# A streaming-encoder block on eight cores: the first loads, the projections and the attention in a new order

## Chip, cores, metric

The kernel runs on one Trainium2 chip, on all 8 cores, each with its own slice of the sequence and no exchange between them. The metric is the device time in microseconds of the slowest core.

## What is computed

One layer on 2048 frames of width 1024. 16 meta tokens stand ahead of the frames. After an RMSNorm one projection gives the inputs of two groups of heads: a sliding-window attention (8 query heads, 2 key heads, head size 64, chunks of 64, a sink for each head) and a gated linear attention (4 heads, key size 64, value size 128) whose state carries over all earlier chunks. Then the output projection, a residual, an RMSNorm, a SwiGLU FFN of width 2816, a residual and a last RMSNorm. Cut to what matters:

```
hn = rms_norm(h, norm1_w)
sq, sk, sv, gq, gk, gv, gg, glr = split(hn @ w_in)
swa_out = swa_sink_attention(sq, sk, sv, sinks, valid)
log_a = log_sigmoid(glr @ gla_gate_w2 + gla_gate_b) / 16
# S_c = diag(prod a) S_{c-1} + sum_j (prod of later a) k_j v_j^T;  o_t = q_t^T S_c
gla_out = rms_norm(chunk_causal_gla(gq, gk, gv, log_a, valid), gla_norm_w) * silu(gg)
h = h + concat(swa_out, gla_out) @ w_out
hn2 = rms_norm(h, norm2_w)
h = h + (silu(hn2 @ w_gate) * (hn2 @ w_up)) @ w_down
out = rms_norm(h, final_norm_w)
```

## The kernel before

**Tiles.** A core owns 2 tiles of 128 frames (t = 0, 1), reads an edge tile (the 64 frames ahead of its own and the meta tokens, n = 2, `EDGE`) and up to 14 prefix tiles (n = 3 to 16), all earlier frames. For the prefix it keeps no values: it sums decayed key times raw input over the prefix (`prefix_sum`) and projects the sum afterwards. Each input tile is loaded transposed (`xt`, for projections) and plain (`x`, for the squares of the norm and the prefix sum).

**Precision.** An operand of the large products is split in a high part (ScalarE, `split_hi`, L293; `split_xt_hi`, L399) and a remainder (VectorE, `split_lo`, L313; `split_xt_lo`, L406), and a product takes three passes of TensorE (`three_pass`, L329 to L333). The norm's factor is applied to results: `rstd` of a tile comes from `squares` (ScalarE, L386) and `norm1_rstd` (GpSimd, L393) and is multiplied in by `q_scale`, `kvg_scale` and `key_out`.

**Weights** come in units of 128 x 1024 f32 (512 KB), in the order of `UNITS`: four of q, four of kvg (keys, values, gated queries), three of kg (keys and gate rank, 272 columns for each slice of 128 inputs), then gg, gv, out and the FFN. A unit lands in one of `STAGE` = 3 buffers and is split into one of 4 slots. `load_unit` (L271) waits until the unit three before it is split: `sp.wait_ge(w_lo_ready, n - STAGE + 1)`. All loads are issued by SyncE in one hand-written order (L1212 to L1257).

**Order.** Every engine has its own list, written out by hand. TensorE runs three products on a memset tile (L1274), then all q units for tiles 0 and 1, then the kvg units for tiles 0, 1 and the edge, with the transposes of q (`q_transposes`) ahead of the last one; then the key projections of tile 0 (`keys_of`; `key_proj` does half of one), which wait in the program for the last kg unit and for `q_sb_out`; the transposes of keys, and attention in four steps s (`scores`, `row_max` on VectorE, `exps` on ScalarE, `prob_transposes`, `own_probs` and `prev_probs`, `weighted_values`, `attention_out`) between key projections of tiles 2 to 7, with the gate chain (`rank_transpose`, `logits`, `gates`, `log_decay`, `decay_sums`, `decay_carry`) among them. Then come the loop over 7 groups of two prefix tiles, the state, the output projection and the FFN.

## Time and profile before

| | |
|---|---|
| time, median of 3 runs | 423.62 us (423.35 to 424.1) |
| profiled execution, span of the slowest core | 425.1 us (core 0) |
| spans of the 8 cores | 416.1 to 425.1 us |
| TensorE matmul, busy | 406.2 us, 96% |
| VectorE, busy | 253.4 us, 60% |
| ScalarE, busy | 222.5 us, 52% |
| moved by DMA | 69.77 MB, mean 164 GB/s |

The span runs from the first to the last instruction of the slowest core; no time of its own is listed for the profiled execution beside this span. It is 1.5 us above the median of the runs. Times in the rows are microseconds from the start of the span; a matmul's shown duration overlaps the next one's, so a pace is read from the distance of two starts.

### The profile page before, as it was taken

Reading aid. Unit: us, or ns where it says so; the run is one execution under the profiler, and the core shown is the slowest. Engines: PE = TensorE matmul, PEld = TensorE weight load, DVE = VectorE, ACT = ScalarE, POOL = GpSimd, SP = SyncE. Lnnn points to the kernel's source line nnn. Section 1 sums busy time; section 2 is a strip of 40 time slices with the busy share of each in tenths; the row PEclk is TensorE's granted clock in tenths of the full one; section 3 lists DMA queues with packets and bytes.
Section 4 is the critical chain, followed back from the end, with each engine's and each line's share of the span. In section 5 each row is a group of like instructions: output and inputs, shape, how many; then the busy total and the mean of one; then the engine's idle time right before and its main releaser. Section 6 shows DMA issues by size and latency. Waiting matters only on the chain.

```text
span 425.1 us, 5959 instructions; the slowest of 8 cores (416.1 to 425.1 us)
## 1 busy us (share of the span) xinstructions
PE 406.2 (96%) x2299; PEld 343.4 (81%) x2299; DVE 253.4 (60%) x368; ACT 222.5 (52%) x347; POOL 25.2 (6%) x48
## 2 busy tenths in 40 slices
PE   5987899999989999999999999999999999999993
PEld 2876888889979988878888888888888888888982
DVE  3554668667867875565886757446445445545515
ACT  3565356667587763665545455434434433534403
POOL 0010001002111220020010000000000000000001
PEclk8899799999999999999999999999999999999998
DMA  6997902426545624042545677556555566555302
GB/s 149 283 299 178 338 10 100 150 100 197 146 152 200 195 75 176 16 166 81 164 124 186 167 240 223 173 195 202 176 187 191 187 198 194 161 199 194 94 0 99
DMA packets 20906, 69.77 MB, mean 164 GB/s; under 512 B 2704, under 2 KB 2960, under 8 KB 20880
## 3 DMA queue, kind: packets, MB, share of 16 engines
q1 hardware_dynamic: 20880, 69.41, 52.0%
q8 instruction: 18, 0.29, 0.3%
q14 instruction: 8, 0.07, 0.0%
HBM read 68.35 MB, written 1.05 MB: 163 GB/s over the span
## 4 chain that ended last, share of the span: by engine, by line
PE 84%; DMA 9%; DVE 2%; ACT 2%; issue 1%; SPq 0%; POOLq 0%; POOL 0%; DVEq 0%; ACTq 0%
PE bank L331 25%; PE bank L333 24%; PE bank L332 24%; DMA stage<-in_w 7%; DMA x_in<-in_x 1%; PE bank L1148 1%; PE bank L766 1%; DVE w_lo L325 1%; PE bank L764 1%; ACT w_hi L310 1%; PE bank L609 1%; PE bank L627 1%; PE bank L696 1%; PE bank L538 0%; PE bank L1095 0%
## 5 line engine op out<-in xcount | busy, mean ns | idle before, releaser
L323 DVE TENSOR_TENSOR w_lo<-stage,w_hi 128x1024 fp32r<-128x1024 f32 x48 | 58.8, 1224 | 49.5 <-ACT w_hi L308 49.3
L308 ACT ACTIVATE w_hi<-stage 128x1024 fp32r<-128x1024 f32 x48 | 51.0, 1062 | 62.6 <-PE bank L333 53.7
L331 PE MATMUL bank<-w_hi,xo_lo 128*128 128x512 f32 (+1 forms) x192 | 72.9, 380 | 4.5 <-DVE w_lo L325 4.5
L333 PE MATMUL bank<-w_hi,xo_hi 128*128 128x512 f32 (+1 forms) x192 | 71.6, 373 | 0.0
L332 PE MATMUL bank<-w_lo,xo_hi 128*128 128x512 f32 (+1 forms) x192 | 71.5, 372 | 0.0
L323 DVE TENSOR_TENSOR wkg_lo<-stage,wkg_hi 128x1024 fp32r<-128x1024 f32 x26 | 32.7, 1256 | 30.1 <-ACT wkg_hi L308 30.1
L331 PEld LDWEIGHTS bank<-w_hi,xo_lo 128*128 128x128 f32 x192 | 36.8, 192 | 12.5 <-issue 4.2
L333 PEld LDWEIGHTS bank<-w_hi,xo_hi 128*128 128x128 f32 x192 | 36.8, 191 | 6.4
L332 PEld LDWEIGHTS bank<-w_lo,xo_hi 128*128 128x128 f32 x192 | 36.9, 192 | 6.0
L308 ACT ACTIVATE wkg_hi<-stage 128x1024 fp32r<-128x1024 f32 x26 | 27.6, 1060 | 26.7 <-PE bank L333 24.0
L331 PE MATMUL bank<-wkg_hi,xo_lo 128*128 128x512 f32 (+1 forms) x96 | 36.7, 382 | 4.4 <-ACT q_sb L809 4.4
L331 PE MATMUL bank<-wkg_hi,xt_lo 128*128 128x272 f32 (+1 forms) x128 | 39.2, 306 | 0.0
L332 PE MATMUL bank<-wkg_lo,xt_hi 128*128 128x272 f32 (+1 forms) x128 | 38.6, 302 | 0.0
L333 PE MATMUL bank<-wkg_hi,xt_hi 128*128 128x272 f32 (+1 forms) x128 | 38.6, 302 | 0.0
L333 PE MATMUL bank<-wkg_hi,xo_hi 128*128 128x512 f32 (+1 forms) x96 | 35.9, 374 | 0.0
L332 PE MATMUL bank<-wkg_lo,xo_hi 128*128 128x512 f32 (+1 forms) x96 | 35.9, 374 | 0.0
L331 PE MATMUL bank<-w_hi,xt_lo 128*128 128x512 f32 (+1 forms) x88 | 32.7, 372 | 0.0
L333 PE MATMUL bank<-w_hi,xt_hi 128*128 128x512 f32 (+1 forms) x88 | 32.6, 370 | 0.0
L332 PE MATMUL bank<-w_lo,xt_hi 128*128 128x512 f32 (+1 forms) x88 | 32.5, 370 | 0.0
L325 DVE SCALAR_TENSOR_TENSOR w_lo<-stage,n,w_hi 128x512 fp32r<-128x512 f32 x32 | 22.6, 749 | 15.2 <-ACT w_hi L310 15.0
L310 ACT ACTIVATE w_hi<-stage,n 128x512 fp32r<-128x512 f32 x32 | 21.4, 715 | 9.8 <-DMA stage<-in_w 8.7
L331 PEld LDWEIGHTS bank<-wkg_hi,xt_lo 128*128 128x128 f32 x128 | 24.1, 188 | 1.6 <-issue 0.6
(202 smaller groups left out, 740.1 us busy)
## 6 DMA issues: line engine op xcount, KB each, us to landing
stage<-in_w SPq DMA_DIRECT2D x87, 512.0 KB, 4.5
x_in<-in_x SPq DMA_DIRECT2D x16, 512.0 KB, 4.3
xt_in<-in_xt SPq DMA_DIRECT2D x15, 512.0 KB, 4.9
stage<-in_w SPq DMA_DIRECT2D x6, 256.0 KB, 8.0
xt_in<-in_xt SPq DMA_DIRECT2D x4, 256.0 KB, 7.3
x_own<-in_x SPq DMA_DIRECT2D x2, 512.0 KB, 9.4
out<-x_own SPq DMA_DIRECT2D x4, 256.0 KB, 2.4
stage<-in_w SPq DMA_DIRECT2D x2, 408.0 KB, 6.1
```

The source lines that it names most:

```text
L308: ins = nc.scalar.activation(hi, stage[n % STAGE][:, c], ACT.Copy)
L310: ins = nc.scalar.activation(hi, stage[n % STAGE][:, c], ACT.Copy, scale=n1[:, k:k + 1])
L323: ins = nc.vector.tensor_tensor(lo, stage[n % STAGE][:, c], hi.bitcast(F32), ALU.subtract)
L325: ins = nc.vector.scalar_tensor_tensor(out=lo, in0=stage[n % STAGE][:, c], scalar=n1[:, k:k + 1], in1=hi.bitcast(F32), op0=ALU.mult, op1=A ...
L331: nc.tensor.matmul(o, a_l, b_h, start=first, stop=False)
L332: nc.tensor.matmul(o, a_h, b_l, start=False, stop=False)
L333: return nc.tensor.matmul(o, a_h, b_h, start=False, stop=last)
L609: nc.tensor.matmul(bank[:, B_DECAY, :], later, la[:], start=g == 0 and i == 0, stop=False, skip_group_check=True)
L627: nc.tensor.matmul(bank[:, B_DECAY, :], rest, la[:], start=False, stop=False, skip_group_check=True)
L696: ins = nc.tensor.matmul(o, q_sb[r, 2 * hs_ + j, c * CH:(c + 1) * CH], windows[r, c * PREV:c * PREV + WIN], start=c != 0, stop=True)
L764: ins = nc.tensor.matmul(o, pt_own[:, head, q], values[0:CH, c + 1, v], start=False, stop=True)
L766: nc.tensor.matmul(o, pt_prev[:, head, q], values[:, c, v], start=True, stop=False)
```

## The change

q and kvg units alternate, and TensorE uses each one for all its tiles as it comes (the first four in halves, `first_dense`, then `own_dense`). The first loads are cut: input tiles in pieces of 256 columns, the first four units in halves, and five of the pieces are issued by ScalarE on its own queue ahead of its table load. The transposed edge tile lands in a buffer of its own. `STAGE` is 6. The plain input tiles and the constants are loaded after the kg units, the constants in two parts, one of which (`carry_sb`) lies where `key_out` later writes. The key projections of tiles 0, 1 and half of the edge come ahead of the transposes of keys and q, and the rest of the attention stage has a new order on all four engines. `key_out` multiplies the keys of prefix and edge tiles by `rstd` a second time, in the same instruction (the raw input in the prefix sum lacks the factor). One more product runs ahead of the first unit.

From the list of SyncE on, lines that are only taken out are left out here (they stand in the kernel above), and the indentation is shortened.

```
-STAGE, RING, WIDE = 3, 4, 6
+STAGE, RING, WIDE = 6, 4, 6
+FIRST, HALVES = 2, 4
...
-    for g in ("q", "kvg"):
-        units += [(g, i, 2 * HALF, HALF, 2 * i) for i in range(4)]
+    units += [(g, i, 2 * HALF, HALF, 2 * i) for i in range(4) for g in ("q", "kvg")]
...
-        setup_sb = q_sb[:].rearrange("p a n -> p (a n)")[:, 0:SETUP]
+        setup_sb = q_sb[:].rearrange("p a n -> p (a n)")[:, 0:SETUP - S_ROW]
+        carry_sb = kk[:, 0, 0:3 * P]
...
+        def load_half(eng, n, j):
+            c = slice(j * HALF, (j + 1) * HALF)
+            eng.dma_start(stage[n][:, c], w[n][:, c]).then_inc(w_loaded[n] if j else first_w_in[n], 16)
+        def first_unit_hi(act, n, j):
+            act.wait_ge(w_loaded[n] if j else first_w_in[n], 16)
+            hi, _, c, k = unit_parts(n)[j]
+            nc.scalar.activation(hi, stage[n][:, c], ACT.Copy, scale=n1[:, k:k + 1]).then_inc(w_hi_ready if j else first_w_hi, 1)
+        def first_unit_lo(dve, n, j):
+            dve.wait_ge(w_hi_ready if j else first_w_hi, n + 1)
+            hi, lo, c, k = unit_parts(n)[j]
+            nc.vector.scalar_tensor_tensor(out=lo, in0=stage[n][:, c], scalar=n1[:, k:k + 1], in1=hi.bitcast(F32),
+                                           op0=ALU.mult, op1=ALU.subtract).then_inc(w_lo_ready if j else first_w_lo, 1)
...
+        def first_dense(pe, g, i):
+            n = UNIT_OF[(g, i)]
+            for j in range(2):
+                k = 2 * i + j
+                pe.wait_ge(w_lo_ready if j else first_w_lo, n + 1)
+                for t in range(OWN if g == "q" else OWN + 1):
+                    cols = HALF if t < OWN else 2 * P
+                    pe.wait_ge(first_lo, (OWN + 1) * i + t + 1)
+                    x_h, x_l = xt_parts(t)
+                    ins = three_pass(bank[:, t if g == "q" else 2 + t, 0:cols], x_h[:, k * P:(k + 1) * P],
+                                     x_l[:, k * P:(k + 1) * P], w_hi[n][:, j * HALF:j * HALF + cols],
+                                     w_lo[n][:, j * HALF:j * HALF + cols], k == 0, False)
+            ins.then_inc(unit_used, 1)
+        def own_dense(pe, g, i):
+            for t in range(OWN if g == "q" else OWN + 1):
+                pe.wait_ge(xt_lo_ready, t + 1)
+                if g == "q":
+                    ins = dense(pe, g, i, t, t)
+                else:
+                    ins = dense(pe, g, i, t, 2 + t, HALF if t < OWN else 2 * P)
+                if i == 3:
+                    ins.then_inc(q_done if g == "q" else kvg_done, 1)
+            if i < 3:
+                ins.then_inc(unit_used, 1)
...
-            c = slice(HALF if n < OWN else 0, D)
-            sp.dma_start(xt_in[:, n % 2, c], xt[n][:, c]).then_inc(xt_loaded[n % 2], 16)
+            if n > EDGE:
+                sp.wait_ge(xt_lo_ready, 1 if n == EDGE + 2 else n - 1)
+            c = slice(HALF if n <= EDGE else 0, D)
+            sp.dma_start(xt_landing(n)[:, c], xt[n][:, c]).then_inc(xt_edge_loaded if n == EDGE else xt_loaded[n % 2], 16)
...
                 dst, scale = gk_own[:, n, :], rstd_meta[:]
+                dve.wait_ge(rstd_ready, n + 1)
...
+                    if i == 0:
+                        dve.wait_ge(carry_set, 1)
...
-            nc.vector.tensor_scalar(dst, bank[:, b, 0:GK], scale, None, ALU.mult)
+            if n < EDGE:
+                nc.vector.tensor_scalar(dst, bank[:, b, 0:GK], scale, None, ALU.mult)
+            else:
+                nc.vector.tensor_scalar(dst, bank[:, b, 0:GK], scale, rstd[:, n:n + 1], ALU.mult, ALU.mult)
...
+        def carry_copy(dve):
+            dve.wait_ge(carry_in, 16)
+            nc.vector.tensor_copy(carry[:], carry_sb).then_inc(carry_set, 1)
...
+                pe.wait_ge(carry_set, 1)
...
+        Q_BANK = (5, 2)
...
+                if j == 2:
+                    pe.wait_ge(kvg_out, 1)
...
         def k_transposes(pe):
+            pe.wait_ge(q_out, OWN)
...
+        load_first(sp, 0, 0)
+        load_first(sp, 0, 1)
+        load_half(sp, 0, 1)
+        load_first(sp, 0, 2)
+        load_half(sp, 1, 1)
+        for t in range(OWN + 1):
+            load_first(sp, 1, t)
+        load_half(sp, 3, 0)
+        load_half(sp, 3, 1)
         load_xt(sp, 0)
         load_xt(sp, 1)
         load_xt(sp, 2)
+        units(4)
         units(5)
+        units(7)
+        sp.dma_start(gwb[:], gw).then_inc(gw_in, 16)
+        units(6)
+        units(N_KG + 0)
+        units(N_KG + 2)
+        units(N_KG + 1)
+        sp.dma_start(carry_sb, setup[:, 0:3 * P]).then_inc(carry_in, 16)
         load_x(sp, 0)
+        load_xt(sp, 3)
+        for dst, src in ((cst[:], consts), (setup_sb, setup[:, S_ROW:SETUP]), (sinki[:], sinks), (vld[:], valid)):
+            sp.dma_start(dst, src).then_inc(c_in, 16)
         load_x(sp, 1)
         load_x(sp, 2)
+        load_xt(sp, 4)
         load_x(sp, 3)
+        load_xt(sp, 5)
+        load_xt(sp, 6)
         load_x(sp, 4)
         load_x(sp, 5)
         load_x(sp, 6)
         load_xt(sp, 7)
+        load_xt(sp, 9)
+        units(N_GG)
         load_xt(sp, 8)
+        units(N_GG + 1, N_GG + 2)
         load_x(sp, 7)
...
-                units(N_GG + STAGE + g - 1)
+                units(N_GG + 2 + g)
...
-        for _ in range(3):
+        for _ in range(4):
...
+        for i in range(FIRST):
+            first_dense(pe, "q", i)
+            first_dense(pe, "kvg", i)
+        for i in range(FIRST, 4):
+            own_dense(pe, "q", i)
+            own_dense(pe, "kvg", i)
         keys_of(0)
+        keys_of(1)
+        key_proj(pe, EDGE, 0)
+        pe.wait_ge(c_in, 16 * CONST_LOADS)
         k_transposes(pe)
+        q_transposes(pe)
+        key_proj(pe, EDGE, 1)
+        rank_transpose(pe, 0)
         scores(pe, 0)
+        keys_of(3)
+        logits(pe, 0)
+        scores(pe, 1)
+        prob_transposes(pe, 0)
+        keys_of(4)
+        scores(pe, 2)
+        weighted_values(pe, 0)
+        own_decays(pe)
+        prob_transposes(pe, 1)
+        key_proj(pe, 5, 0)
+        weighted_values(pe, 1)
+        scores(pe, 3)
+        rank_transpose(pe, 1)
+        prob_transposes(pe, 2)
+        key_proj(pe, 5, 1)
+        logits(pe, 1)
+        keys_of(6)
+        weighted_values(pe, 2)
         decay_sums(pe, 0)
+        keys_of(7)
+        prob_transposes(pe, 3)
         decay_carry(pe, 0)
+        weighted_values(pe, 3)
         rank_transpose(pe, 2)
...
+        load_half(act, 0, 0)
+        act.dma_start(n1[:], n1w).then_inc(n1_in, 16)
+        load_half(act, 1, 0)
+        load_half(act, 2, 0)
+        load_half(act, 2, 1)
         nc.scalar.preload_act_table_set("natural_log_exp_and_others")
         def units(*numbers):
             for n in numbers:
                 split_hi(act, n)
+        split_first_hi(act, 0, 0)
+        act.wait_ge(n1_in, 16)
+        first_unit_hi(act, 0, 0)
+        split_first_hi(act, 0, 1)
+        first_unit_hi(act, 0, 1)
+        split_first_hi(act, 0, 2)
+        first_unit_hi(act, 1, 0)
+        first_unit_hi(act, 1, 1)
+        for t in range(OWN + 1):
+            split_first_hi(act, 1, t)
+        for n in range(2, HALVES):
+            first_unit_hi(act, n, 0)
+            first_unit_hi(act, n, 1)
         split_xt_hi(act, 0)
         split_xt_hi(act, 1)
         split_xt_hi(act, 2)
+        units(4)
         units(5)
+        units(6)
+        units(7)
+        units(N_KG + 0)
+        units(N_KG + 1)
+        units(N_KG + 2)
+        split_xt_hi(act, 3)
         squares(act, 0)
         squares(act, 1)
+        squares(act, 2)
         for t in range(OWN):
             q_scale(act, t)
+        split_xt_hi(act, 4)
+        act.wait_ge(c_in, 16 * CONST_LOADS)
+        gq_copy(act)
         q_copy(act, 0)
         q_copy(act, 1)
+        rank_copy(act, 0)
         squares(act, 3)
         exps(act, 0)
         gates(act, 0)
         split_xt_hi(act, 5)
+        exps(act, 1)
+        own_probs(act, 0)
+        squares(act, 4)
+        squares(act, 5)
+        split_xt_hi(act, 6)
+        own_probs(act, 1)
+        own_exps(act)
         exps(act, 2)
+        rank_copy(act, 1)
+        split_x_hi(act, act_copy, 2)
         own_probs(act, 2)
+        split_xt_hi(act, 7)
+        gates(act, 1)
+        la_split_hi(act, 0)
+        decay_exp(act, 0)
         exps(act, 3)
+        squares(act, 6)
+        key_hi(act, 0)
         own_probs(act, 3)
...
+        split_xt_lo(dve, 3)
+        key_out(dve, 0)
         for t in range(OWN + 1):
             kvg_scale(dve, t)
+        values_copy(dve)
         keys_copy(dve)
         key_out(dve, 1)
+        split_xt_lo(dve, 4)
+        rank_rest(dve, 0)
         dve.wait_ge(sinks_ready, 2)
         row_max(dve, 0)
+        carry_copy(dve)
         key_out(dve, EDGE)
+        split_x(dve, 0)
+        row_max(dve, 1)
         prev_probs(dve, 0)
+        log_decay(dve, 0)
+        split_xt_lo(dve, 5)
+        split_x(dve, 1)
         attention_out(dve, 0)
         key_out(dve, 3)
+        key_out(dve, 4)
+        row_max(dve, 2)
         prev_probs(dve, 1)
+        split_xt_lo(dve, 6)
         attention_out(dve, 1)
+        rank_rest(dve, 1)
+        key_out(dve, 5)
         prev_probs(dve, 2)
         own_kdecs(dve)
+        split_xt_lo(dve, 7)
         log_decay(dve, 1)
         la_split_lo(dve, 0)
+        row_max(dve, 3)
+        split_x_lo(dve, 2)
+        key_decay(dve, 0)
+        attention_out(dve, 2)
+        prev_probs(dve, 3)
+        key_lo(dve, 0)
+        key_out(dve, 6)
         attention_out(dve, 3)
...
-    nc = bacc.Bacc("TRN2", target_bir_lowering=False)
+    nc = bacc.Bacc("TRN2", target_bir_lowering=False, dynamic_dma_scratch_size=2048)
```

## Rows read from the trace of the kernel before

**Rows 1.** The page: busy time of the engines, and TensorE's granted clock in 40 slices.
```profile
PE 406.2 (96%) x2299; PEld 343.4 (81%) x2299; DVE 253.4 (60%) x368; ACT 222.5 (52%) x347; POOL 25.2 (6%) x48
...
PEclk8899799999999999999999999999999999999998
```

**Rows 2.** Waits of TensorE, core 0: us in total, times, longest.
```profile
PE bank L331 <- DVE w_lo L325: 4.5, 3, 3.4
PE bank L331 <- ACT q_sb L809: 4.4, 1, 4.4
```

**Rows 3.** Windows of core 0: busy (instructions) by engine, PEclk, DMA share, GB/s.
```profile
0.00:10.00 10.00, 5.04 (x8) 2.24 (x9) 2.90 (x7) 3.94 (x5) 0.29 (x5) 0.89 0.68 140
10.00:20.00 10.00, 10.00 (x36) 7.95 (x34) 5.89 (x9) 5.07 (x8) 0.00 (x0) 0.76 1.00 287
20.00:30.00 10.00, 9.72 (x46) 7.70 (x45) 4.10 (x6) 7.47 (x12) 1.50 (x4) 1.00 0.94 298
30.00:40.00 10.00, 8.86 (x50) 7.31 (x48) 6.74 (x17) 6.11 (x12) 0.91 (x3) 1.00 0.73 185
40.00:50.00 10.00, 5.91 (x32) 5.94 (x32) 3.92 (x8) 4.00 (x7) 0.81 (x3) 0.66 0.95 288
...
60.00:110.00 50.00, 49.88 (x431) 43.64 (x430) 36.41 (x67) 34.28 (x75) 4.79 (x10) 1.00 0.37 120
110.00:125.00 15.00, 13.64 (x84) 11.88 (x83) 10.54 (x17) 9.77 (x17) 2.35 (x4) 1.00 0.56 163
125.00:400.00 275.00, 274.97 (x1417) 231.75 (x1416) 166.46 (x206) 141.90 (x190) 13.41 (x18) 1.00 0.53 171
```

**Rows 4.** The same view, two stretches of one microsecond.
```profile
7.00:8.00 1.00, 0.00 (x0) 0.00 (x0) 0.00 (x0) 0.60 (x1) 0.00 (x0) 0.95 1.21 401
...
42.00:43.00 1.00, 0.00 (x0) 0.00 (x0) 0.00 (x0) 0.95 (x3) 0.00 (x0) 0.52 1.10 340
```

**Rows 5.** Timeline of TensorE, core 0: start, duration, line, tile, [idle before].
```profile
1.56 4.09 PE L1274 MATMUL bank<-glr 128*96 128x480 f32 x6 [1.56 <-DVE glr L1613]
9.05 0.77 PE L331 MATMUL bank<-w_hi,xo_lo 128*128 128x512 f32 x1 [3.40 <-DVE w_lo L325]
...
10.47 0.63 PE L331 MATMUL bank<-w_hi,xo_lo 128*128 128x512 f32 x1
10.90 0.63 PE L332 MATMUL bank<-w_lo,xo_hi 128*128 128x512 f32 x1
...
25.07 0.39 PE L331 MATMUL bank<-w_hi,xo_lo 128*128 128x512 f32 x1
25.30 0.39 PE L332 MATMUL bank<-w_lo,xo_hi 128*128 128x512 f32 x1
...
44.09 0.57 PE L331 MATMUL bank<-wkg_hi,xo_lo 128*128 128x272 f32 x1 [4.42 <-ACT q_sb L809]
...
47.18 0.43 PE L332 MATMUL bank<-wkg_lo,xo_hi 128*128 128x272 f32 x1
47.41 0.43 PE L333 MATMUL bank<-wkg_hi,xo_hi 128*128 128x272 f32 x1
...
49.06 0.29 PE L332 MATMUL bank<-wkg_lo,xo_hi 128*128 128x272 f32 x1
49.19 0.29 PE L333 MATMUL bank<-wkg_hi,xo_hi 128*128 128x272 f32 x1
```

**Rows 6.** The same view, core 4: its first product of a weight unit.
```profile
10.31 0.56 PE L331 MATMUL bank<-w_hi,xo_lo 128*128 128x512 f32 x1 [3.63 <-DVE w_lo L325]
```

**Rows 7.** Timeline of SyncE, core 0: issue of the last kg unit's load.
```profile
35.90 0.33 SPq L279 DMA_DIRECT2D stage<-in_w  x1
```

**Rows 8.** Timeline of ScalarE and GpSimd, core 0.
```profile
7.40 1.40 ACT L310 ACTIVATE w_hi<-stage,n 128x512 fp32r<-128x512 f32 x2 [1.22 <-DMA stage<-in_w]
...
37.62 1.06 ACT L391 ACTIVATE state<-x_in 128x1024 f32<-128x1024 f32 x1
42.05 0.94 ACT L310 ACTIVATE wkg_hi<-stage,n 128x272 fp32r<-128x272 f32 x2 [3.27 <-DMA stage<-in_w]
...
39.18 0.55 POOL L397 TENSOR_TENSOR rstd<-ms,neg_half 128x1 f32<-128x1 f32 x1
```

More of the change, by code:

```diff
@@ L210, in build @@
         n1_in, c_in, n2_in, fw_in = sem("n1_in"), sem("c_in"), sem("n2_in"), sem("fw_in")
-        CONST_LOADS = 5
+        CONST_LOADS = 4
+        carry_in, gw_in = sem("carry_in"), sem("gw_in")
         w_loaded = [sem(f"w_loaded{i}") for i in range(STAGE)]
         w_hi_ready, w_lo_ready, unit_used = sem("w_hi_ready"), sem("w_lo_ready"), sem("unit_used")
-        xt_loaded = [sem(f"xt_loaded{i}") for i in range(2)]
+        xt_loaded, xt_edge_loaded = [sem(f"xt_loaded{i}") for i in range(2)], sem("xt_edge_loaded")
         x_own_loaded = [sem(f"x_own_loaded{i}") for i in range(OWN)]
@@ L302, in split_hi @@
                 act.wait_ge(proj_done, TILES)
-            for j, (hi, _, c, k) in enumerate(unit_parts(n)):
-                if n < STAGE and j == 1:
-                    ins.then_inc(first_w_hi, 1)
-                    act.wait_ge(w_loaded[n], 16)
+            for hi, _, c, k in unit_parts(n):
                 if k is None:
@@ L313, in split_lo @@
         def split_lo(dve, n):
-            if n < STAGE:
-                dve.wait_ge(first_w_hi, n + 1)
-            else:
-                dve.wait_ge(w_hi_ready, n + 1)
-            for j, (hi, lo, c, k) in enumerate(unit_parts(n)):
-                if n < STAGE and j == 1:
-                    ins.then_inc(first_w_lo, 1)
-                    dve.wait_ge(w_hi_ready, n + 1)
+            dve.wait_ge(w_hi_ready, n + 1)
+            for hi, lo, c, k in unit_parts(n):
                 if k is None:
@@ L456, in key_proj @@
                     pe.wait_ge(w_lo_ready, UNIT_OF[("kg", 2)] + 1)
-                    pe.wait_ge(q_sb_out, 2)
                 elif n >= 2:
@@ L1306, in _ @@
-                rank_transpose(pe, 0)
-                for s in range(4):
-                    prob_transposes(pe, s)
-                    if s < 3:
-                        scores(pe, s + 1)
-                    key_proj(pe, EDGE + 1 + s, 0)
-                    if s == 2:
-                        rank_transpose(pe, 1)
-                    if s < 3:
-                        weighted_values(pe, s)
-                        key_proj(pe, EDGE + 1 + s, 1)
-                    else:
-                        key_proj(pe, EDGE + 1 + s, 1)
-                        weighted_values(pe, s)
-                    if s == 0:
-                        logits(pe, 0)
-                    elif s == 1:
-                        own_decays(pe)
-                    elif s == 2:
-                        logits(pe, 1)
+                keys_of(3)
@@ L1479, in _ @@
+                gq_copy(act)
                 q_copy(act, 0)
                 q_copy(act, 1)
-                split_xt_hi(act, 3)
+                rank_copy(act, 0)
                 squares(act, 3)
-                act.wait_ge(c_in, 16 * CONST_LOADS)
-                gq_copy(act)
                 exps(act, 0)
-                rank_copy(act, 0)
-                split_xt_hi(act, 4)
-                own_probs(act, 0)
-                exps(act, 1)
-                squares(act, 4)
-                own_probs(act, 1)
@@ L1637, in _ @@
                 nc.vector.tensor_scalar(nsink[:], sinkb[:], -1.0, None, ALU.mult).then_inc(sinks_ready, 1)
-                units(*range(7, N_GG))
+                split_xt_lo(dve, 3)
+                key_out(dve, 0)
                 for t in range(OWN + 1):
                     kvg_scale(dve, t)
-                split_xt_lo(dve, 3)
+                values_copy(dve)
                 keys_copy(dve)
-                key_out(dve, 0)
-                values_copy(dve)
                 key_out(dve, 1)
+                split_xt_lo(dve, 4)
```

185 lines of the change are left out of this document (55 added, 130 removed).

## Prediction

> **What bounds the kernel now.** I read the page first: TensorE is busy for 406.2 of 425.1 us, and its clock is down in two places only, slices 2 and 5 of 40, and a little at the ends [rows 1]. From 125 to 400 us it has 0.03 us of idle in 275 [rows 3]: nothing this change does to loads or order can shorten that stretch, for its products are the same. So the question is what the first 125 us hold besides products. The list of TensorE's waits names the two large items: 4.5 us in three waits for weights to be split, the longest (3.4) ahead of the first unit, and 4.4 us in one wait whose releaser by semaphore is `q_sb` [rows 2]. The program shows that this second wait is a pair: `key_proj` of tile 0 wants the last kg unit and `q_sb_out`, and ScalarE does the q copies behind that same kg unit. ScalarE had itself waited 3.27 us for its DMA [rows 8], which SyncE could issue only at 35.90 [rows 7], because with three buffers it waits for the unit three before. So that gap is one of loads, not of attention.
>
> The clock I read in the windows. TensorE stops after the three products on the memset tile at 1.56 + 4.09 = 5.65 us [rows 5]; the clock is at 0.95 of full between 7 and 8 us [rows 4], so it falls to half (1.2 GHz) at about 7.9, 2.3 us after the stop. A mean of 0.76 between 10 and 20 us [rows 3] is 4.8 us at half, so it rises at 14.8. The second stop begins at 44.09 - 4.42 = 39.67; the clock falls at about 42.0 [rows 4], again 2.3 us later, and the mean of 0.66 between 40 and 50 is 6.8 us at half, up to 48.8. One 512-column product takes 0.43 us at half clock and 0.23 at full; one of 272 columns 0.23 and 0.13 [rows 5].
>
> **The change, part by part**, for core 0, against its span.
>
> *First product earlier: -0.8.* Before, the first weight half is the third load of one queue and ScalarE takes it at 7.40 [rows 8]; the first product follows at 9.05 [rows 5], after 1.6 us of splits. After, it is ScalarE's first issue, 0.9 us sooner, and the input piece beside it has half the bytes. Moved ahead of ScalarE's table load are five issues; ScalarE is idle until the data lands, so they cost nothing; without that cover they would cost five issues of about 0.4. The landing itself may gain less, since bytes of two queues now share one stream. Bounds: +0.6 (all five pieces of ScalarE ahead) and -1.9.
>
> *No half clock at the start: -2.7.* From 9.05 to 14.8 there are 5.75 / 0.43 = 13 products at half clock, 0.2 us too long each: 2.7. The fourth warm product adds 4.09 / 3 = 1.4 us and ends at 7.0; the first real one comes at about 8.3. A pause of 1.3 us is shorter than the 2.3 after which the clock fell twice. Bounds: -2.7 and 0.
>
> *Waits among q and kvg: -1.5, and +0.8 for new ones.* Of the 4.5 us of waits for splits, 1.1 lie behind the first product [rows 2], and each restart costs 0.1 more. They go: the later units have six buffers. New ones come in the first 20 us. One q unit feeds 12 products (2.7 us), one kvg unit 12 long and 6 short ones (3.4), so the order of after wants 1.05 MB of weights and 0.39 MB of input in the first 6.2 us, 232 GB/s, where before q alone wanted 190. Stream before: 1.40 MB by 10 us, 4.3 MB by 20, 7.25 MB by 30 [rows 3]. Laid against that, units 0 and 1 with their seven smaller pieces (about 1.8 MB) are in at 11.5 us, where TensorE, at 8.3 plus 6 + 6 products, is ready at 11.1; from unit 4 on the stream is ahead. ScalarE's list puts input pieces between the weight halves, 0.7 + 0.75 us of split behind each. I take 0.8 us, bounds 0 and 4.
>
> The Trainium skill (DMA: Bandwidth & Descriptors, "Queues, rings and completion order") says that SyncE and ScalarE own one row of rings each on the same 16 engines, and that an engine goes round between rows with work, packet by packet. By that rule ScalarE's 1 MB of halves takes every second packet, and the edge tile's first piece comes behind 1.3 MB instead of 0.8, at about 10 us instead of 8.5. That would make the new waits about 1 us; without sharing they would be near 0. No trace of before has loads on two queues.
>
> *The gap ahead of the keys: -6.7.* 4.4 us of wait, 0.2 of restart, and (48.8 - 44.1) / 0.227 = 21 products at half clock, 0.1 us too long each, 2.1. After, everything up to the last kg unit is 1.57 MB of transposed input, 4.19 of q and kvg, 0.07 and 1.11 of kg: 6.95 MB, in by about 29 us; before, 9.1 MB stood ahead of it, plus the wait for a buffer. TensorE reaches the keys at 8.3 + 24.7 (48 + 48 products of 0.228 and 24 of 0.118) + 1.6 of waits and restarts = 34.6. ScalarE's and VectorE's splits of kg end by 33. `q_sb_out` is no longer asked for there. Bound: with the stream 15% slower the units still are in by 34, so at worst -5.
>
> *The transposes: +0.5.* What is late next is the norm. `k_transposes` wants all of `q_out` and `kvg_out`, which want `rstd` of the edge, so the third plain tile; on SyncE's queue it stands behind 6.95 + 0.20 + 4 x 0.52 + 0.38 MB, 9.6 with itself. 7.25 MB at 30 us and 298 GB/s from there [rows 3] give 38. Then squares (1.25), GpSimd (0.85), and q_scale on ScalarE (1.25) beside `kvg_scale` on VectorE: 41.3. TensorE has 60 key products of 0.126 = 7.5 us to do first and arrives at 42.1. The margin is 0.8 us; behind this wait stand every score and the gate chain. I take 0.5; bounds 0 and, with the stream at 250 GB/s, 3.
>
> *The attention stage: 0.* From 60 to 110 us TensorE idles 0.12 us [rows 3], so a new order can win next to nothing and can lose. Walking the lists, the tight places are `row_max` of step 2 behind a tile split and two `key_out`s, and `weighted_values` of step 0 behind `own_probs`, which ScalarE reaches after gates and exps; each comes within half a microsecond of TensorE. Bounds -1 and +3. The second factor in `key_out` rides in an instruction that exists; VectorE is busy at 60%, so even 0.1 us on each of 15 is hidden. `carry_copy` (0.4) is hidden the same way; without VectorE's slack they would cost 2.
>
> *The loop's gap: -0.7.* Between 110 and 125 us core 0 idles 1.36 us [rows 3], a plain tile that came late. The loads are as before, earlier against the loop; I take half. Bounds -1.4 and 0.
>
> *The slowest core: +0.8.* The metric is the slowest of eight, and core 0 was one of the earliest starters: core 4 began at 10.31 [rows 6]. With 8 chances the worst core has some extra wait; bounds 0 and 2.
>
> Code from 125 us on, six buffers in the FFN and the smaller scratch: 0, as TensorE has no idle there to give.
>
> Sum: -0.8 - 2.7 - 1.5 + 0.8 - 6.7 + 0.5 - 0.7 + 0.8 = -10.3. The span 425.1 becomes 414.8. The median of the runs stands 1.5 below the profiled span, and 423.6 - 10.3 = **413.3 us**.
>
> **Rivals.**
> - *The clock falls at the start all the same* (first product later than about 9.3, or pauses behind it add up): the 2.7 come back, 416.0. For it: on core 0 the stop of 3.4 us did it [rows 2]; against: 1.3 us is far from it.
> - *The wait moves to the transposes*: the third plain tile lands 4 us later than I have it, TensorE waits 3.2 more and may lose clock on some products: 416.5 to 418. For it: 0.8 us of margin and 9.6 MB on one queue; against: 298 GB/s held while that queue was full.
> - *The new order stalls TensorE in attention*, one wait of half a microsecond in each of four steps and two in the gate chain: 3 us, 416.3.
> - *It is better than I think*: the stream starts faster on two queues, no new waits, attention gains 1: 410.
> - *Slower than before*: two queues with 1 KB rows draw less than one did. It decides at the transposes: to lose 10.3 us the third plain tile must land at about 47 (8.1 us of wait, 2.2 of half clock). 8.2 MB in the 37 us from 10 on is 220 GB/s, against 287 and 298 in the rows. Below 220 the change is slower; at 200 it gives about 428. Rows with 185 GB/s exist, but there the queue had run empty [rows 3, 7].
>
> **How the numbers follow.** Forecast (411 to 415.5) 0.45, clock 0.12, transposes 0.13, attention 0.10, better 0.14, slower 0.05, and 0.01 that gains and losses cancel. The range reaches from the better case to the far end of the transposes' case, 409.0 to 418.0, and leaves out a few parts of each end and the slower case. Faster by over 0.2% (about what a measurement can tell from no change) 0.94, within it 0.01, slower 0.05.
>
> **What would show each step.** First product near 8.3 and clock at 1.00 throughout the first 30 us; no TensorE wait over 1 us ahead of the keys, which start near 35; transposes near 42 with a wait under 1 us; the second step's scores near 50; the loop over prefix groups near 80; 125 to 400 us without idle. Wrong, if the DMA rate between 10 and 40 us is under 250 GB/s, if a granted clock of 0.50 stands in the first 50 us, or if waits of TensorE for `row_max`, `exps` or `prev_probs` add up to over 2 us.

## The result, and the profile after

The changed kernel takes 417.72 us (median of 4 executions, 417.1 to 420.08) beside 423.49 us of the kernel before (423.18 to 424.1): a ratio of 0.9871, 95% interval 0.9838 to 0.9903. The change is faster by 1.3%, 5.5 to 5.8 us; 10.3 us were forecast. The time lies inside the range of 409.0 to 418.0 by 0.3 us and outside the forecast's own 411 to 415.5. It stands where the rival with a wait at the transposes had it (416.5 to 418), and that wait did not come: the agreement with the range is luck. Many executions on these chips were disturbed, with TensorE's mean clock near 0.92 on two or more cores; they are in no median or ratio here, and where only such a profile is to be had, only the spans of its other cores are read, which the text names.

The page of the changed kernel's slowest core, core 4: busy times, TensorE's clock in 40 slices, and the two queues of loads (packets, MB, share of 16 DMA engines).
```profile
PE 401.9 (97%) x2301; PEld 340.7 (82%) x2301; DVE 253.8 (61%) x372; ACT 223.0 (54%) x351; POOL 25.2 (6%) x48
...
PEclk9999999989999999999999999999999999999997
...
q1 hardware_dynamic: 21024, 68.35, 49.5%
q10 hardware_dynamic: 720, 1.05, 1.2%
```

The low slices 2 and 5 of [rows 1] are gone. In their place is a new one, slice 9, at 83 to 93 us. TensorE's waits in the same trace (us in total, times, longest):
```profile
PE bank L333 <- DVE w_lo L328: 3.0, 1, 3.0
PE bank L333 <- DVE w_lo L312: 1.8, 1, 1.8
PE bank L1335 <- DVE glr L1676: 1.6, 1, 1.6
PE bank L333 <- issue: 0.5, 1, 0.5
PE bank L813 <- DVE pt_prev L796: 0.2, 1, 0.2
```

The 4.4 us for `q_sb` [rows 2] have no successor. The 3.0 is the stop ahead of the first product, and the 1.8 is new: unit 4, the first of the rounds with whole loads. The windows of core 4, columns as in [rows 3]:
```profile
0.00:10.00 10.00, 5.46 (x9) 2.07 (x10) 1.97 (x7) 3.42 (x6) 0.29 (x5) 1.00 0.74 174
10.00:20.00 10.00, 9.85 (x46) 8.04 (x46) 7.03 (x13) 6.11 (x12) 0.00 (x0) 1.00 1.00 292
20.00:30.00 10.00, 8.24 (x40) 6.75 (x39) 6.91 (x11) 7.54 (x13) 0.00 (x0) 1.00 0.71 236
30.00:40.00 10.00, 10.00 (x62) 9.00 (x60) 4.21 (x13) 4.29 (x8) 0.75 (x2) 1.00 0.96 312
40.00:50.00 10.00, 10.00 (x97) 9.62 (x96) 9.02 (x24) 7.42 (x13) 1.87 (x7) 1.00 0.40 135
...
80.00:90.00 10.00, 9.36 (x59) 7.20 (x58) 5.42 (x11) 4.85 (x8) 0.00 (x0) 0.83 0.50 196
...
125.00:400.00 275.00, 274.91 (x1419) 231.96 (x1418) 161.51 (x197) 136.74 (x181) 11.16 (x14) 1.00 0.50 164
```

On this core the granted clock is shown as 1.00 in the first 50 us, where [rows 3] have 0.89, 0.76 and 0.66; from 30 to 50 us TensorE has no idle. Two limits to that. The warm products ran at half pace at first, whatever the view says of these microseconds: core 4's weight loads for them start 0.80 us apart from 2.48 to 4.88 and 0.40 apart from 5.46 on. And core 6 did lose its clock from 10 to 20 us:
```profile
10.00:20.00 10.00, 10.00 (x41) 8.15 (x41) 7.39 (x14) 6.38 (x13) 0.00 (x0) 0.83 0.97 271
```

TensorE's timeline on core 4 (start, duration, line, tile, idle before) gives the milestones: warm products, first product, unit 4, transposes, first products of the loop.
```profile
1.57 5.26 PE L1335 MATMUL bank<-glr 128*96 128x480 f32 x8 [1.57 <-DVE glr L1676]
9.80 0.50 PE L333 MATMUL bank<-w_hi,xo_lo 128*128 128x512 f32 x1 [2.97 <-DVE w_lo L328]
...
24.64 0.47 PE L333 MATMUL bank<-w_hi,xo_lo 128*128 128x512 f32 x1 [1.75 <-DVE w_lo L312]
...
44.66 0.49 PE L867 MATMUL bank<-cst,kvg_tok 128*128 128x128 f32 x3
...
83.53 0.58 PE L333 MATMUL bank<-x_hi,kd_lo 128*128 128x512 f32 x1 [0.47 <-issue]
84.77 0.63 PE L333 MATMUL bank<-x_hi,kd_lo 128*128 128x512 f32 x1
```

The transposes come at 44.66 without a wait. The loop starts at 79.9 to 83.5 us on the eight cores, where the kernel before had 85.0 to 92.3. But two `L333` products are 1.24 us apart with two others between them, 0.41 each, the pace of half clock. One-microsecond windows of the same core show the fall:
```profile
81.00:82.00 1.00, 1.00 (x20) 0.74 (x16) 0.86 (x4) 0.00 (x0) 0.00 (x0) 1.00 1.02 418
82.00:83.00 1.00, 1.00 (x14) 0.61 (x12) 0.17 (x1) 0.00 (x0) 0.00 (x0) 1.00 1.03 422
83.00:84.00 1.00, 0.53 (x3) 0.40 (x3) 0.67 (x2) 0.90 (x2) 0.00 (x0) 0.87 0.45 172
84.00:85.00 1.00, 1.00 (x4) 0.81 (x3) 0.54 (x1) 0.43 (x1) 0.00 (x0) 0.50 0.00 0
...
87.00:88.00 1.00, 1.00 (x6) 0.82 (x5) 0.00 (x0) 0.94 (x2) 0.00 (x0) 0.93 0.94 356
```

From 83.7 to 87.1 the clock is at half (1.2 GHz): 3.4 us in which half the work is done, 1.7 us. Ahead of it TensorE was busy from 80.5 to 83.06, but with the weighted values of the fourth step (some 15 products of 64 columns in each microsecond, on 64 or 80 rows) and two transposes, and then it stopped for 0.47 us. The mean clock from 80 to 90 us is 0.83 on cores 0, 4, 5 and 7 and 1.00 on the others. From the loop's first product to the last of the kernel the four take 325.5 to 326.2 us, the others 324.0 to 324.5. All eight run the same list; what decides on which of them the clock falls is not shown.

### The profile page after: what moved, and what is told of

It reads as the page before. It is cut to its first block, busy times and chain, and to the rows that moved or that the text cites. A ratio compares the mean times of both kernels' runs of the same rounds, so it can differ in the third digit from the quotient of the medians.

```text
span 415.9 us, 5985 instructions; the slowest of 8 cores (412.0 to 415.9 us)
## 1 busy us (share of the span) xinstructions
PE 401.9 (97%) x2301; PEld 340.7 (82%) x2301; DVE 253.8 (61%) x372; ACT 223.0 (54%) x351; POOL 25.2 (6%) x48
## 4 chain that ended last, share of the span: by engine, by line
PE 90%; DMA 3%; SPq 2%; issue 2%; DVE 1%; ACT 1%; POOLq 0%; POOL 0%; ACTq 0%; DVEq 0%
PE bank L333 27%; PE bank L334 26%; PE bank L335 26%; DMA stage<-in_w 3%; PE bank L1200 1%; PE bank L813 1%; PE bank L811 1%; PE bank L656 1%; SPq L446 1%; PE bank L674 1%; SPq L318 1%; PE bank L743 1%; PE bank L578 1%; PE bank L557 1%; PE bank L1147 0%
## 5 line engine op out<-in xcount | busy, mean ns | idle before, releaser
L333 PE MATMUL bank<-w_hi,xo_lo 128*128 128x512 f32 (+1 forms) x192 | 71.5, 372 | 4.9 <-DVE w_lo L328 3.0
L335 PE MATMUL bank<-w_hi,xo_hi 128*128 128x512 f32 (+1 forms) x192 | 70.6, 368 | 0.0
L334 PE MATMUL bank<-w_lo,xo_hi 128*128 128x512 f32 (+1 forms) x192 | 70.5, 367 | 0.0
L333 PEld LDWEIGHTS bank<-w_hi,xo_lo 128*128 128x128 f32 x192 | 36.2, 188 | 12.2 <-DVE w_lo L328 4.1
L333 PE MATMUL bank<-wkg_hi,xt_lo 128*128 128x272 f32 (+1 forms) x128 | 38.8, 303 | 0.0
L333 PE MATMUL bank<-wkg_hi,xo_lo 128*128 128x512 f32 (+1 forms) x96 | 35.4, 368 | 0.0
L334 PE MATMUL bank<-wkg_lo,xo_hi 128*128 128x512 f32 (+1 forms) x96 | 35.0, 364 | 0.0
L335 PE MATMUL bank<-wkg_hi,xo_hi 128*128 128x512 f32 (+1 forms) x96 | 34.9, 364 | 0.0
L333 PE MATMUL bank<-w_hi,xt_lo 128*128 128x512 f32 (+1 forms) x88 | 32.7, 372 | 0.0
L333 PE MATMUL bank<-x_hi,kd_lo 128*128 128x512 f32 x60 | 24.6, 410 | 0.5 <-issue 0.5
L333 PEld LDWEIGHTS bank<-wkg_hi,xt_lo 128*128 128x128 f32 x128 | 24.1, 188 | 1.0 <-issue 0.2
L334 PEld LDWEIGHTS bank<-wkg_lo,xt_hi 128*128 128x128 f32 x128 | 24.1, 188 | 0.8
```

Source lines behind the costliest of these rows:

```text
L333: nc.tensor.matmul(o, a_l, b_h, start=first, stop=False)
L334: nc.tensor.matmul(o, a_h, b_l, start=False, stop=False)
L335: return nc.tensor.matmul(o, a_h, b_h, start=False, stop=last)
```

## Experiments

**1. How long is the kernel before, core by core?** The same file again.

> The kernel before, unchanged, so that more than one execution of it is seen. Theory A: the execution profiled before (span 425.1) was some 3.5 us longer than its usual one, and a time is a span plus about 2 us as with the changed kernel (418.0 against 415.9); then most spans of this kernel lie near 421.5 and the times near 423.5. Rival B: spans are near 425 as profiled, and what lies outside the span grew with the change (a second DMA queue to set up); then the spans here are 424 to 425 while the times are 423.5.

Twelve executions: median 423.5 us (421.94 to 424.73), ratio to the other runs of before 0.9994 [0.9977, 1.0011]. In each the time is the slowest span plus 1.9 to 2.0. Over all 57 executions of the kernel before that count the slowest span has a mean of 421.8 and a median of 421.6; the largest is 424.7. The profiled one that the prediction was worked out from had 425.1: longer than any of them. The spans here:
```profile
core 0: 421.2 us, clock 0.983
core 1: 415.7 us, clock 0.998
core 2: 422.7 us, clock 0.979
core 3: 415.6 us, clock 0.992
```
Its slowest core, core 2, has the gap too, but nothing at 110 to 125 us (columns as in [rows 3]):
```profile
0.00:10.00 10.00, 4.42 (x6) 1.53 (x6) 1.50 (x5) 2.95 (x4) 0.29 (x5) 0.93 0.73 161
10.00:20.00 10.00, 9.38 (x32) 7.57 (x33) 7.32 (x11) 6.36 (x10) 0.00 (x0) 0.73 0.79 261
...
40.00:50.00 10.00, 6.33 (x30) 6.36 (x31) 3.84 (x7) 4.00 (x7) 0.96 (x2) 0.66 1.02 302
110.00:125.00 15.00, 15.00 (x94) 13.62 (x93) 12.61 (x19) 11.69 (x20) 2.72 (x6) 1.00 0.65 207
```
The 1.36 us that [rows 3] show there belong to that one execution.

**2. The changed kernel again.**

> The changed kernel, unchanged, for the distribution of its slowest core. Theory A: spans 413.5 to 417, times 416.5 to 419, ratio 0.985 to 0.989. Rival B expects the same times; the two differ in the run beside it.

Cores 2, 3, 6 and 7 have 414.5, 413.4, 413.5 and 412.4 us, within the 412.0 to 415.9 of the first execution. The one execution whose time counts took 421.17 us (slowest span 419.0, core 7), above the 416.5 to 419 that I had expected. No ratio.

**3. The loads part alone, on the kernel before.** In this kernel the q transposes also overwrite the PSUM bank of tile 0's key projection, so the keys of tile 0 are others; no instruction is left out.

```diff
-STAGE, RING, WIDE = 3, 4, 6
+STAGE, RING, WIDE = 6, 4, 6
-                    pe.wait_ge(q_sb_out, 2)      # in key_proj, tile 0
 # SyncE: constants and third plain tile behind the last kg unit
 # TensorE: q_transposes behind keys_of(0) instead of inside the kvg loop
```

> The kernel before with the loads part alone: six weight buffers, kg units loaded ahead of the constants and of the later plain tiles, transposes of q behind the keys of tile 0, the keys no longer waiting for the q copies. First unit, q before kvg and the attention lists stay. If the gap ahead of the keys with its half clock is the main item (my sum had 6.7 of 10.3 us), this alone makes 4 to 6 us: about 418.5. Rival: the gap moves to the transposes, because the edge's plain tile now comes later, and it gains under 2 us.

Six executions: 418.62 us (417.55 to 419.37), ratio 0.9875 [0.9852, 0.9898]. That is the whole measured gain of the change. In the profiled execution all cores lie between 414.4 and 415.7.

**4. The clock ahead of the loop.** In the changed kernel, the weighted values of the fourth step go between the key products, not behind them:

```diff
-                keys_of(7)
+                key_proj(pe, 7, 0)
                 prob_transposes(pe, 3)
-                decay_carry(pe, 0)
+                key_proj(pe, 7, 1)
                 weighted_values(pe, 3)
+                decay_carry(pe, 0)
```

> The changed kernel with the last weighted_values between key projections and the carry products instead of right ahead of the loop. In the trace of the changed kernel the clock fell at about 83 us on cores 0, 4, 5 and 7 and stayed at half for some 4 us. Theory: small products in a row did that; here the clock stays at 1.00 from 60 to 110 us on all cores and the time falls by 1 to 1.7 us against the changed kernel. Rival: the fall has another cause or the slowest core is not one of those; no difference (under 0.4 us).

One execution, 418.17 us, and no ratio. Cores 0 to 3, 6 and 7 of the profile have 412.9 to 414.1 us, with the clock at 1.00 from 60 to 110 us on all but core 2 (0.97). The fall is nearly gone. In its place stands a wait of 1.1 us for `probs`, on each of cores 0, 1, 6 and 7, that the changed kernel does not have. What the edit is worth in time is not measured; the one execution shows none of the 1 to 1.7 us that I had expected.

**5. Four warm products, alone.** On the kernel before, `range(3)` becomes `range(4)`.

> The kernel before with the fourth warm product alone. In the two executions of the kernel before that are profiled, most cores show half clock from about 8 to 15 us; the pause between warm products and first unit is 3.3 to 4.4 us. If the shorter pause keeps the clock up on most cores, as my forecast had it (2.7 us on each), the loop starts 2 to 3 us earlier only where loads do not hold TensorE anyway; as the kg loads set the gap ahead of the keys, I now expect the gain to be eaten there: time within 0.5 us of before. Rival (my forecast's reading): 1.5 to 2.7 us faster.

Nine executions, median 423.5 us, ratio 0.9999 [0.9976, 1.0022]: nothing. In the profiled execution the mean clock of cores 1 to 4 is 0.996 or 0.997, but it is the late starter, core 5, that sets the time (421.4 us), with the first product at 10.0:
```profile
0.00:10.00 10.00, 6.24 (x8) 2.09 (x9) 2.06 (x6) 3.48 (x5) 0.29 (x5) 1.00 0.75 161
10.00:20.00 10.00, 9.99 (x37) 7.99 (x38) 6.76 (x10) 6.29 (x10) 0.00 (x0) 0.83 0.91 277
```
And what a core gains ahead of the gap it can lose again there. Core 0 has its first product at 8.23 and the clock at 1.00 from 10 to 20 us, and still waits 3.34 us for the keys, which start at 41.87; its span is 420.9:
```profile
41.87 0.57 PE L331 MATMUL bank<-wkg_hi,xo_lo 128*128 128x272 f32 x1 [3.34 <-ACT q_sb L809]
```

**6. One queue for the first loads.** ScalarE's five pieces go to SyncE's queue, in the changed kernel.

```diff
+                load_half(sp, 0, 0)              # SyncE, between the pieces of the input
+                sp.dma_start(n1[:], n1w)
-                load_half(act, 0, 0)             # ScalarE; units 1 and 2 alike
-                act.dma_start(n1[:], n1w).then_inc(n1_in, 16)
```

> The changed kernel with all first loads on SyncE, in the order in which TensorE needs them, none on ScalarE. If two queues share one stream, the first product comes at the same time (8.5 to 10 us) and the time stays within 0.5 us; what lies outside the span shrinks by 0.2 us. Rival: issuing on one queue is the limit (0.45 us for each issue, 13 issues ahead of unit 3): first waits grow, 1 to 2 us slower.

Cores 2 to 7 have 413.2 to 414.3 us, within the range of experiment 2 and of the first profile: no difference is seen. The first product comes at 7.4 to 9.5 us on the eight cores, beside 7.4 to 9.8 with two queues. The wait for unit 4 is there too, 0.2 to 1.1 us on cores 2 to 7, beside 0.2 to 1.8. One part of what I expected missed: what lies outside the span did not shrink. In all seven executions the time is the slowest span plus 2.1 to 2.2, as in the changed kernel, though ScalarE's queue carries no load.

**7. The old attention lists in the changed kernel.** From the second step's keys to the loop, the lists of the three engines are those of before; for TensorE:

```diff
-                keys_of(3)
-                logits(pe, 0)
-                scores(pe, 1)
                 prob_transposes(pe, 0)
-                keys_of(4)
-                scores(pe, 2)
+                scores(pe, 1)
+                key_proj(pe, 3, 0)
                 weighted_values(pe, 0)
...
```

> The changed kernel with the attention stage from the first scores on in the order of the kernel before, on TensorE, ScalarE and VectorE. My forecast had this part at 0. If that holds, the loop over prefix groups starts within 0.5 us of the changed kernel relative to the transposes, and, as the last weighted_values no longer stands right ahead of the loop, the clock does not fall at 83 us: 0 to 1.5 us faster than the changed kernel. Rival: the new order earns something by moving work from the tight place into loads' time: 1 to 3 us slower.

Cores 2, 3, 6 and 7 have 422.2, 419.2, 419.5 and 422.4 us, 6 to 10 us more than the same cores in experiment 2; the one execution whose time counts took 429.32 us. Both that I had written down missed (faster by up to 1.5, or slower by 1 to 3). Waits of TensorE on core 2:
```profile
PE bank L780 <- ACT probs L767: 3.0, 1, 3.0
PE bank L333 <- DVE w_lo L328: 2.2, 2, 1.5
...
PE bank L656 <- DVE la_lo L644: 1.6, 1, 1.6
```
The changed kernel does the keys of tile 1 and half those of the edge ahead of the transposes. With the old lists nothing is left to do between the first scores and the probabilities that ScalarE makes of them. The stop of 3.0 us costs clock as well, 0.69 from 50 to 60 us on this core:
```profile
50.00:60.00 10.00, 9.52 (x83) 7.89 (x84) 2.45 (x7) 3.71 (x15) 0.74 (x2) 0.69 0.04 17
```

**8. The changed kernel mended.** The edit of 4, and two more for the waits of core 4: n1 ahead of the first weight half on ScalarE's queue, and unit 4 ahead of the edge tile's second half on SyncE, ScalarE and VectorE.

```diff
-                load_half(act, 0, 0)
                 act.dma_start(n1[:], n1w).then_inc(n1_in, 16)
+                load_half(act, 0, 0)
-                load_xt(sp, 2)
                 units(4)
+                load_xt(sp, 2)
```

> The changed kernel with three edits: last weighted_values between key projections, norm weights as ScalarE's first load, unit 4 loaded and split ahead of the edge tile's second half. Expected from the waits of the changed kernel (0.2 to 1.8 us for unit 4, up to 0.6 for the norm weights, 1.7 of half clock on half of the cores): slowest core 1.5 to 3 us sooner, time 415 to 416.5. Rival: the slowest core is set by when loads land, whatever the order: 417 to 418.

Three executions of 416.68, 417.05 and 417.44 us: a ratio of 0.984 [0.9786, 0.9895] to the kernel before. The interval overlaps that of the changed kernel, so the two are not told apart; the median, 417.05, is above the 415 to 416.5 that I had expected and in the range of the rival. In the profiled execution all cores lie between 412.7 and 414.5. Core 4:
```profile
PE bank L333 <- DVE w_lo L328: 2.5, 3, 1.3
...
PE bank L780 <- ACT probs L767: 1.1, 1, 1.1
PE bank L333 <- DVE w_lo L312: 0.3, 1, 0.3
```
The wait for unit 4 is down from 1.8 to 0.3 there, but cores 0, 2 and 5 have 1.3, 1.6 and 1.1 us of it. And the edit of 4 brings the wait for `probs`, 1.1 us on all eight cores, which takes back most of the 1.7 that the clock cost on four. The window from 80 to 90 us, core 4, has the clock at 1.00:
```profile
80.00:90.00 10.00, 10.00 (x67) 8.66 (x68) 6.70 (x9) 6.86 (x10) 1.60 (x2) 1.00 0.47 139
```

**9. Six buffers alone, on the kernel before.** Only `STAGE` and the scratch are changed; order of loads, the wait for `q_sb_out` and all lists stay.

> The kernel before with one part of the change: six landing buffers for weight units instead of three (with the smaller scratch that makes room), its order of loads, splits and products untouched, the q copies still asked for ahead of the first keys. Theory A, the gap ahead of the keys is one of loads and order: the buffers take away only SyncE's waits (it issued the last kg unit at 35.9 us), but the constants and plain tiles still stand ahead of that unit, 9.1 MB, so it lands some 2 us earlier at best and half of the 4.4 us wait stays: 421 to 422.5. Theory B, the three buffers were the whole cause: the time of the kernel before with all of the loads part, 418.6, and keys that start at 36 to 37 us.

Four executions of 417.62 to 419.97 us, median 419.4, ratio 0.9889 [0.9859, 0.9919]. My theory A (421 to 422.5) missed: the buffers alone give nearly everything. The smaller scratch goes with them and is not measured apart; for the buffers speaks what the trace shows. SyncE issues the last kg load at 22.62 on core 4 (23.80 on core 0) instead of 35.90 [rows 7], and the stream that had sunk to 185 GB/s [rows 3] does not sink. The issue, TensorE's wait, and windows of core 4:
```profile
22.62 0.45 SPq L279 DMA_DIRECT2D stage<-in_w  x1
```
```profile
PE bank L331 <- ACT q_sb L809: 0.9, 1, 0.9
```
```profile
20.00:30.00 10.00, 9.00 (x46) 7.51 (x45) 4.44 (x8) 6.98 (x11) 1.50 (x4) 1.00 0.98 314
30.00:40.00 10.00, 8.90 (x54) 7.65 (x53) 7.89 (x21) 8.06 (x15) 1.19 (x3) 1.00 0.97 293
40.00:50.00 10.00, 10.00 (x96) 9.65 (x96) 6.08 (x19) 3.78 (x14) 0.74 (x2) 1.00 0.78 260
```
By 40 us 10.7 MB are in, 9.1 before (each the sum of its windows). The wait for `q_sb` is 0.9 us on core 4, 0.2 to 1.7 on the eight, in place of 4.4 on core 0, and from 40 to 50 us the clock is 1.00 on all. The keys start at 37.7 to 40.4, later than the 36 to 37 of theory B. My prediction had the wait for a buffer in this gap, but gave it no price beside that of the order.

**10. The new attention lists alone, on the kernel before.** The reverse of 7, with the wait on `own_kdec`.

> The kernel before with one part of the change: the lists of TensorE, ScalarE and VectorE from the second step of attention to the loop over prefix groups as in the changed kernel (with the wait on own_kdec that this order needs), loads and all before it untouched. Theory A, as in the prediction, the order of the attention stage alone is worth nothing: 423.5 within 1 us. Theory B, from the changed kernel with the old lists, which was 6 us slower on its undisturbed cores: the new lists earn 4 to 6 us by themselves, 418 to 419.5. Theory C, they cost a fall of TensorE's clock at the loop: 425.

Seven executions, median 424.1 us, ratio 1.0009 [0.9994, 1.0025]: nothing.

**11. Loads part and attention lists together, on the kernel before.**

> The kernel before with the loads part (418.6 alone) and the attention part of the change, without the halves on two queues and without q and kvg in alternation (as in the kernel with the loads part alone, the q transposes overwrite the bank of tile 0's key projection). Theory A, loads are the whole gain: 418.6 within 1 us. Theory B, the attention lists earn something once the loads are early: 413 to 416. Theory C, they bring the fall of the clock ahead of the loop and cost 1 to 2 us: 420.

Three executions of 418.38, 418.47 and 421.28 us, ratio 0.9894 [0.9861, 0.9928]: that of the loads alone. In the third, which is the profiled one, core 2 got its first weights so late (first product at 13.6 us) that it alone set the time:
```profile
PE bank L331 <- DVE w_lo L325: 6.9, 1, 6.9
```
The fall of the clock ahead of the loop is there on five of the eight cores (0.83 from 80 to 90 us), while experiment 3, with the same loads and the old lists, has 1.00 on all. With the loads of before (experiment 10) two cores have it, 0.85 on core 3 and 0.96 on core 5. So the new lists bring it, as theory C had it, though not on every core. Core 4 of 11, then of 3:
```profile
80.00:90.00 10.00, 9.60 (x53) 7.64 (x54) 5.39 (x10) 5.46 (x9) 0.74 (x2) 0.83 0.16 55
```
```profile
80.00:90.00 10.00, 10.00 (x59) 8.86 (x59) 7.11 (x11) 5.68 (x9) 0.00 (x0) 1.00 0.44 158
```
Leaving core 2 out, the loop starts at 82.7 on the mean of the cores, 1.2 us ahead of experiment 3 (83.9); the clock takes about that much back.

**12. The second factor left out.** In the changed kernel, `key_out` of the edge and prefix tiles multiplies by one factor, so the second scale is missing from those keys.

> The changed kernel with one factor instead of two in key_out of the prefix tiles (the scale by each row's root mean square is left out of the edge and prefix keys' second use, so the output is another). Theory A, the second factor rides in the same instruction and VectorE has slack: the time of the changed kernel, 417.7 within 0.9 us, mean duration of that instruction the same within 0.03 us. Rival: the second scalar operand makes each of 15 instructions longer by 0.1 us or more and VectorE is late with some: 1 to 2 us less.

One execution, 418.3 us, no ratio. The instruction with both factors, and then with one (core 2 of each kernel):
```profile
L528 DVE TENSOR_SCALAR kk<-bank,rstd 128x256 f32<-128x256 f32 x14 | 7.6, 540 | 3.6 <-PE bank L335 1.6 <-issue 1.0 <-POOL rstd L425 1.0
```
```profile
L525 DVE TENSOR_SCALAR kk<-bank,rstd 128x256 f32<-128x256 f32 x14 | 6.7, 478 | 1.6 <-PE bank L335 1.6
```
62 ns each, 0.9 us of VectorE in all. That is twice the 0.03 us that I had allowed, and nothing is to be seen in the time, as far as one execution can tell.

## Why the prediction missed

**The step that failed is the base of the sum.** It reads: "The median of the runs stands 1.5 below the profiled span, and 423.6 - 10.3 = **413.3 us**". A time and a span were compared. In the 57 executions named in experiment 1 the time is the span plus 1.8 to 2.0, so the profiled execution itself took about 427.0, and the span that belongs to the median is 421.7. That execution was 3.4 us longer than the median one, and what was read from it was taken off the median. Like from like, the forecast span was 414.8; with 1.9 around it that is 416.7, and 417.72 was measured. The profiled span after is 415.9. So 3.4 of the 4.4 us of error are the base; the 1.0 that is left lies in the steps below. 0.2 of it is outside the span: the changed kernel's time is its span plus 2.1 to 2.2. So is that of every kernel made from it, the one without loads on ScalarE's queue too (experiment 6), and the cause stays open.

Where core 0's surplus sat, its milestones show. The loop's first product on core 0 of before, and on core 2 of experiment 1:
```profile
91.84 0.47 PE L331 MATMUL bank<-x_hi,kd_lo 128*128 128x512 f32 x1
```
```profile
91.92 0.47 PE L331 MATMUL bank<-x_hi,kd_lo 128*128 128x512 f32 x1
```
From there to the end core 0 took 333.3 us (91.8 to 425.1), core 2 of experiment 1 took 330.8 (to 422.7). So most of the surplus lay behind the loop's start, where the sum took only 0.7 off. With the loop at 82.2, as forecast for the slowest core, a time of 413.3 leaves 413.3 - 1.9 - 82.2 = 329.2 us from the loop's start to the end; no core in any profile of this case took less than 330.4. Core 4 of the changed kernel takes 332.4, of which 1.7 is the new fall of the clock.

The same error can be read from the terms, and this second reading is not to be added to the first. Alone, the six buffers gave 4.7 us where the term of the gap is 6.7, and the fourth warm product gave nothing where the clock's term is 2.7. Both terms were read from core 0 of one long execution, and they are too large for the time, which is set by another core from one execution to the next.

**First product, -0.8.** Right for core 0 (8.1 after, 9.05 before, by the sum 8.3), not for the core that counts: core 4 starts at 9.80, 1.5 later than forecast.

**No half clock at the start, -2.7.** On seven cores the clock stays at 1.00, as forecast, but the reason given does not carry it. The argument was a pause of 1.3 us against the 2.3 after which the clock had fallen. Core 4 stops for 2.97 us and keeps it; core 6 stops for 2.18 and has 0.83 from 10 to 20 us. The length of the stop alone does not decide. The gain in time was not there to have for the fourth product alone (ratio 0.9999). It was read on one early core, while the time is set by the slowest.

**Waits among q and kvg, +0.8 for new ones.** 1.8 us on core 4, all of it at unit 4 (rate 236 GB/s from 20 to 30 us), though the prediction had the stream ahead of TensorE from there on. Inside the bounds of 0 and 4. In the first rounds new waits of 0.7 to 1.1 us stand on cores 0, 2 and 3 and none on the others; with one queue cores 6 and 7 have 0.4 and 1.1. The Trainium skill (DMA: Bandwidth & Descriptors, "Queues, rings and completion order") has each engine go round between the rows of rings, packet by packet, and by that rule new waits of about 1 us were expected there. Experiment 6 shows like spans and like waits from one queue; no run here tells whether the packets alternate.

**The gap ahead of the keys, -6.7.** Right as a mechanism: no wait, no fall of clock, keys at 33.6 to 37.1. Experiments 3 and 9 show its cause, three buffers, and how much it is worth to the time: 4.7 us (0.0111 x 423.6), 2.0 less than the term. The 6.7 of core 0 are not the gap of every core: in the profiled execution of before, core 3 reached its keys at 39.3, 4.8 us ahead of core 0, and ended at 416.1.

**The transposes, +0.5.** No wait there; TensorE arrives at 44.7, not 42.1. The rival that put 4 us here is out, and so is the one with a stream below 220 GB/s (236 to 312 from 10 to 40 us on core 4).

**Attention, 0.** Right for the kernel before (1.0009), for a reason that I had not seen. The order ahead of the scores uses up the products that had filled the pause behind them; the new lists put others there. Either half of that alone is worth 0 or costs 6 us; both together give about nothing. What I had not named, though it lies inside the bounds of -1 and +3, is the fall of the clock ahead of the loop: 1.7 us on core 4, and three more cores have it.

**The loop's gap, -0.7, and the slowest core, +0.8.** The first was an item of one execution. The second was too small: by the sum the loop starts at 91.8 - 10.4 = 81.4, at 82.2 on the slowest core, and core 4 starts it at 83.5. Its first product is 1.5 us and its new wait 1.0 us over their terms, 2.5 in all, where the loop comes 2.1 later than 81.4; the 0.4 between the two I cannot place.

**Where the rest of the change went.** Six buffers give 0.9889, the full change 0.9871: the difference, 0.8 us, is less than the intervals resolve. In the traces the loop starts at 79.9 to 83.5 us (mean of the cores 81.9) instead of 83.3 to 86.0 (84.7) with six buffers alone, 2.8 us earlier. Four cores give back about 1.7 of it to the clock from there on, and the slowest of eight is one of them. In the mended kernel the loop starts at 81.4 to 83.2 (82.2), behind its wait for `probs`, and the clock stays up; whether its 0.984 is a gain over 0.9871 the intervals do not tell.

## What to carry to other kernels

Make the sum against the same execution that it was read from, time against time, and look at whether that execution is a usual one (other cores, other runs) before its waits are counted as savings. A DMA rate that dips while the queue's issuer waits for a free buffer is the first thing to remove: here it alone was worth 4.7 of 5.5 us. An order of work that fills one pause takes its filler from another; try both changes together and each alone.

## What the runs showed that I had not expected

TensorE's granted clock fell to half at 83.7 us though the engine is shown as busy from 80.5 to 83.06, with 64-column products and two transposes; with key products of 272 columns and the carry products of 256 and 512 behind those small ones it stayed at 1.00 there (experiment 8, core 4). In that order the stop of 0.47 us is gone too, so which of the two did it is open. It did not fall on core 4 after a stop of 2.97 us behind four warm products, but on core 6 of the same execution it did after one of 2.18. One scalar operand more costs VectorE 62 ns on a 128x256 tile (478 to 540). The first product of the changed kernel comes at 7.4 to 9.8 us on the eight cores of one execution, and in experiment 11 at 7.9 to 13.6: that spread is part of the time of a kernel on eight cores.
